# Six buffers instead of seven for the gathered expert rows

### What does this kernel compute?

```python
s_top, i_top = lax.top_k(s, PEER_TOPK)
...
def expert_block(args):                       # blocks of 128 tokens
    h_blk, i_blk, g_blk = args
    act = jax.nn.gelu(jnp.einsum('td,ted->te', h_blk, down[i_blk]), approximate=False)
    return jnp.einsum('te,ted->td', act * g_blk, up[i_blk])
...
x = x + gt2 * peer_ffn(...)
# second block, first layer: pooling mixer, then a gated MLP with a convolution
x = x + g1 * _pool_mixer(h, pool_w[j], pool_b[j], pool_scale[j])
x = x + g2 * _conv_ffn(_modulate(_rmsnorm(x, norm_w[i, 1]), sh2, sc2), ...)
```

### What does the change do?

The buffers are numbered 0 to 6 in `self.places`: 0 and 1 in `wring`, 2 the one at the old output columns, 3 to 6 the other `row` buffers. Number 2 is no longer given to a gathered row. The order is 0, 1, 3, 4, 5, 6 in turn, and step j waits for `pg_sum` of step j-6. The loads that follow into these places wait for the last step that used them: the pooling band (into number 2) for nothing, the pooling weights (number 3) for step 506 in place of 507, the first two MLP tiles for step 511 in place of 505 (number 1) and for step 510 in place of 511 (number 0).

```diff
@@ class Experts
         opens = [0] * early
         last, slot, back = [-len(opens) + n for n in range(len(opens))], [], []
         for j in range(self.ROWS):
-            n = min((n for n in range(len(opens)) if opens[n] <= j), key=lambda n: last[n])
+            n = min((n for n in range(len(opens)) if n != 2), key=lambda n: last[n])
             slot.append(n)
             back.append(last[n] if last[n] >= 0 else None)
             last[n] = j
         return slot, back
+
+    def final(self, n):
+
+        return max(j for j in range(self.ROWS) if self.slot[j] == n)
@@ class PoolMix, loads
-        po.wait_ge(*P.at("pg_sum", 506))
         e.dma_start(self.band, ...)
-        po.wait_ge(*P.at("pg_sum", 507))
+        po.wait_ge(*P.at("pg_sum", P.experts.final(3)))
         e.dma_start(self.pw, ...)
@@ class Tail, sy
-        firsts = {1: ("pg_sum", 505), 0: ("pg_sum", 511), 2: ("s_weight_free", 36), 3: ("s_weight_free", 37)}
+        firsts = {1: ("pg_sum", P.experts.final(1)), 0: ("pg_sum", P.experts.final(0)), 2: ("s_weight_free", 36), 3: ("s_weight_free", 37)}
```

### Where does the old version spend its time?

How to read it: one execution, slowest core, us unless ns; L and a number is a source line. 1 busy time by engine, 2 the same in 40 slices (tenths; PEclk the granted TensorE clock), 3 DMA queues, 4 the chain that set the end, 5 groups by cost and what they waited for, 6 DMA issues and landing times.

```text
span 3774.9 us, 59546 instructions
## 1 busy us (share of the span) xinstructions
PE 3334.5 (88%) x24177; PEld 1910.5 (51%) x24177; DVE 2409.5 (64%) x4781; ACT 1115.2 (30%) x2905; POOL 1014.4 (27%) x1021
## 2 busy tenths in 40 slices
PE   7998899899998876665557999999999998999998
PEld 4556666788876322121122333233368854468863
DVE  3865635687857767588777777763444147457765
ACT  2442212444422332333334334432222023410000
POOL 1024410345420333333332333332200000034442
PEclk8999999999999999778888999999999999999999
DMA  4157630000024999999999999999824421012233
GB/s 183 45 193 254 226 112 23 2 11 3 3 85 156 403 415 417 405 413 416 406 413 354 370 379 369 366 359 371 317 105 145 134 72 46 1 67 90 90 123 144
DMA packets 146412, 800.88 MB, mean 212 GB/s; under 512 B 13934, under 2 KB 33773, under 8 KB 62812
## 3 DMA queue, kind: packets, MB, share of 16 engines
q0 software_dynamic: 76048, 543.64, 36.5%
q1 hardware_dynamic: 68940, 251.34, 18.3%
q10 hardware_dynamic: 1152, 2.10, 0.1%
HBM read 794.92 MB, written 2.10 MB: 211 GB/s over the span
## 4 chain that ended last, share of the span: by engine, by line
PE 54%; DVE 12%; DMA 10%; ACT 4%; issue 1%; POOL 0%; DVEq 0%; ACTq 0%; POOLq 0%
PE bank L104 19%; PE bank L2705 8%; PE bank L3147 8%; DMA row<-in_experts,idxs 7%; PE bank L3163 4%; PE bank L4237 3%; DMA wring<-in_experts,idxs 3%; DVE row L2907 2%; PE bank L3939 2%; PE bank L2668 1%; PE bank L1108 1%; PE bank L1089 1%; DVE wring L2907 1%; PE bank L1880 1%; PE bank L1854 1%
## 5 line engine op out<-in xcount | busy, mean ns | idle before, releaser
L2705 PE MATMUL bank<-row,dg 64*64 64x512 f32 x2920 | 441.5, 693 | 197.5 <-ACT dg L2810 195.7
L2907 DVE CUSTOM_DVE_ANT_0 row<-row,bank 128x1024 f32<-128x1024 f32 x365 | 445.8, 1221 | 196.5 <-DMA row<-in_experts,idxs 159.2
L2974 POOL DMA_INDIRECT row<-in_experts,idxs x365 | 358.1, 981 | 723.8 <-PE bank L2705 679.0
L3147 PE MATMUL bank<-s_hid,wring 128*128 128x512 f32 x704 | 344.5, 616 | 0.0
L2705 PEld LDWEIGHTS bank<-row,dg 64*64 64x64 f32 x2920 | 98.7, 144 | 462.0 <-issue 460.8
L104 PE MATMUL bank<-hT,wring 128*128 128x256 f32 (+1 forms) x864 | 285.2, 490 | 3.1 <-ACT sq L898 3.0
L2801 ACT ACTIVATE act<-dots 128x2 f32<-128x2 f32 x256 | 51.9, 203 | 719.3 <-DVE dots L2907 704.4
L2705 PE MATMUL bank<-wring,dg 64*64 64x512 f32 x1176 | 176.5, 683 | 83.7 <-ACT dg L2810 82.2
L2974 POOL DMA_INDIRECT wring<-in_experts,idxs x147 | 144.8, 985 | 366.6 <-PE bank L2705 268.3
L3147 PEld LDWEIGHTS bank<-s_hid,wring 128*128 128x128 f32 x704 | 121.0, 189 | 221.0 <-issue 219.3
L2907 DVE CUSTOM_DVE_ANT_0 wring<-wring,bank 128x1024 f32<-128x1024 f32 x147 | 179.6, 1222 | 79.5 <-DMA wring<-in_experts,idxs 65.6
(11 more groups left out here) (731 smaller groups left out, 6378.8 us busy)
## 6 DMA issues: line engine op xcount, KB each, us to landing
wring<-in_ffn_up SPq DMA_DIRECT2D x66, 1024.0 KB, 4.8
wring<-in_ada_w SPq DMA_DIRECT2D x64, 1024.0 KB, 5.9
wring<-in_ffn_down SPq DMA_DIRECT2D x32, 704.0 KB, 4.0
wring<-in_ffn_w_down SPq DMA_DIRECT2D x20, 1024.0 KB, 6.1
wring<-in_w_in SPq DMA_DIRECT2D x7, 2048.0 KB, 7.9
wring<-in_peer_w_query SPq DMA_DIRECT2D x8, 1024.0 KB, 26.5
wring<-in_attn_w_qkv SPq DMA_DIRECT2D x3, 2048.0 KB, 7.7
row<-in_experts,idxs POOLq DMA_INDIRECT x365
```

The lines of the kernel that those rows point to most:

```text
L2705: ins = e.matmul(ks[t][64 * half:64 * half + 64, :], self.dg[u % 4][p, 0:64], row[p, 1024 + half * 512:1536 + half * 512], start=(x == 0), ...
L2907: e.tensor_tensor_reduce(row, row, P.pairs[0], 1.0, 0.0, MUL, ADD, self.dots[:, g % 2, x:x + 1]).then_inc(*V.up("pg_dot", j))
L2974: e.indirect_dma_start(self.places[r], None, P.i["experts"], bass.IndirectOffsetOnAxis(ap=idu[:, b, j % 128:j % 128 + 1], axis=0)).then_in ...
L3147: ins = pe.e.matmul(self.ku, w[:, c, j * 128:(j + 1) * 128], self.hid[:, :, c, :], start=(c == 0), stop=(c == 7))
```

### What were the times without the change?

| what | before |
|---|---|
| time, median of 3 runs | 3785.42 us (3785.0 to 3788.5) |
| profiled execution, its own time | 3776.86 us |
| its span in the profile | 3774.9 us |
| mean granted TensorE clock | 0.952 |
| TensorE / VectorE / ScalarE / GpSimd busy | 88% / 64% / 30% / 27% |
| gathers into `row` and `wring` buffers | 365 and 147, from 1197.55 us to 2705.3 us |
| read from HBM | 794.92 MB |

### What was expected?

The prediction took rows 0 to about 290 of the expert stage to be bound by the gathers, with TensorE setting the pace behind. It summed 3785.4 + 10 (hold-ups) + 2 (start) = 3797 us, range 3783 to 3830.

### What happened to the run time?

New time over old: 1.0064, so slower.

| what | before | after |
|---|---|---|
| time, median of 4 runs | 3785.21 us (3784.27 to 3788.5) | 3810.76 us (3802.46 to 3812.28) |
| ratio after / before | | 1.0064, 95% interval 1.005 to 1.0078 |
| span of the profiled execution | 3774.9 us | 3809.4 us |
| mean granted TensorE clock | 0.952 | 0.945 |
| VectorE's idle time that a gather ended | 224.8 us, 174 times | 324.5 us, 237 times |

The kernel became slower by 25.6 us in the medians; the ratio of the runs is 1.0064. The profiled executions stand 34.5 us apart, more than the medians, mostly since that of the kernel before, at 3776.86 us, lies 8 us under the median of its runs.

What follows compares the result with a forecast made beforehand.

Steps and rivals of the forecast that it cites:

- The main term: Expert stage, rows 0 to about 290: deep VectorE hold-ups with six buffers cost 5 to 20 us, likeliest 10.
- moments with an empty queue: Gather-bound rows: the DMA queue runs dry by an estimated 0.5 to 1 us at each deep hold-up.
- the expert steps up to about 290 are bound by the gathers: Expert stage, rows 0 to about 290: DMA engines busy without a break at 412 GB/s, 2.54 us a row; TensorE 60% busy.
- one buffer less takes its price there where buffers are held long: Expert stage: each gather is issued about 2.5 us later, which costs only where VectorE's selection work holds rows back.
- deep hold-ups of VectorE: Places in 290 rows where VectorE's selection work holds rows back: 10 to 20 estimated, 0.5 to 1 us each.
- at other places there is room: Gather-bound rows away from the deep hold-ups: enough gathers stay queued, so issuing one row later costs nothing.
- The price of a gather in the prediction: Expert stage: a 1 MiB load of other weights lands in 4.8 us (median); a gather's issue alone takes 0.95.
- the third gather's wait at the start: Start of the gathers: without the buffer given up, one row less is in hand, at most 2.5 us; 2 in the sum.
- the two weight loads which move at the end: After the last row: two loads move by a few rows, users come some 60 us later; counted as zero.
- gathers land fast enough for six buffers: Expert stage, strongest way to the other side: all engines stay fed at every hold-up, only the start remains, 3786 us.

### Why the prediction came out right

The time was forecast at 3797 us within 3783 to 3830, slower the likeliest; it is 3810.76. That one buffer less thins the stream of gathers was right. The main term was too small by half, and the way it was priced, by moments with an empty queue, was mostly wrong; the range was wide enough to hold the result all the same.

- *That the expert steps up to about 290 are bound by the gathers, and that one buffer less takes its price there where buffers are held long.* The first part is shown, the second in part only (next point). With all seven buffers in place but each released one step later the kernel took 3810.21 us, as with six; giving up another place took 3810.64 us. **The main cause of the 25.6 us is that fewer gathers are under way** (2.8 in place of 3.3 in the mean of steps 100 to 296): of the 34.4 us by which the profiled execution's last dot product is later, 23.0 come up in these steps, while the rate falls from 408 and 417 to 383 and 392 GB/s (1600 to 1800 us). The number under way puts all eight kernels in order, whatever makes it, with one step of 0.01 us the other way: seven buffers without VectorE's choice of experts 3.6 and 2.62 us a row, seven 3.3 and 2.68, six with a shorter hold 3.2 and 2.67, six without the choice 2.9 and 2.69, the three of 3810 us 2.8 and 2.78 to 2.79, five buffers 2.3 and 3.16.
- *That the queue runs dry by 0.5 to 1 us at each of 10 to 20 deep hold-ups of VectorE, likeliest 10 us together, and that at other places there is room.* This is the step that failed: those steps lost 23.0 us, and most of it is no empty queue. No DMA packet was under way for 5.7 us of them, against 1.7 us before, so 4.0 us more. The rest goes with a queue that is short and not empty: fewer than 16 packets were under way for 76 us, against 29 us before, and one row of the kernel after came 3.36 us behind the row ahead of it, with two other gathers under way when its own was issued. And there was no room elsewhere: with VectorE's choice of experts left out, six buffers still took 3777.0 us where seven took 3762.2, and lost 13.1 us in the same steps, with no moment without a packet in either (fewer than 16 of them for 42 us with six, 11 us with seven). The price of a gather in the prediction, 4.8 us for a load and 0.95 for the issue, was not too low: the quickest gather took 5.4 us with its issue.
- A sum by rounds puts the runs in order, but doesn't give their size. Six buffers go round in 6 x 2.54 = 15.2 us at the full rate, seven in 17.8, five in 12.7. A round needs at least the 5.4 us of the quickest gather and the time from a landing to the next gather into that buffer. By the trace's landings and issues, in steps 100 to 200 with six buffers, that time is 7.5 us in the mean, 9.4 at the 90th percentile and 11.1 at the longest: 12.9, 14.8 and 16.5 us for the round. There seven buffers would cover all of it, six cover all but the longest 8 of 100, five are short in the mean; the runs lost 0, 25 and 153 us. But by this sum six would lose only 3.7 us in these 100 steps, where the trace has 13.3; gathers that share the engines take longer than the quickest, 8.5 us in the median. So the sum is a floor.
- Where ScalarE made the weights of every step alone, the buffers were held 5.6 us in the mean of steps 100 to 200, and six were as fast as seven of the kernel before through steps 100 to 296; the whole kernel then took 3762.15 us. Seven buffers with single steps were not run.
- The Trainium skill ("DMA: Bandwidth & Descriptors", section "Anatomy of one DMA — SWDGE (gpsimd) path") gives a DMA from GpSimd about 2.0 us plus its bytes at 436 GB/s; for 1 MiB that is an estimate of 4.4 us. The traces have 5.4 us for the quickest gather from the start of its issue, and 4.5 us without the 0.95 us of GpSimd's instruction, close to that estimate; a round holds the issue too, so the 5.4 us decide.
- *That the third gather's wait at the start costs at most 2.5 us.* It was 3.4 us at step 8, a little over the bound. That one row less is in hand is a reason that fits; the third gather's own wait is not: with number 2 kept and number 6 given up that gather went out at once, and step 8 was 3.7 us late all the same.
- *That the two weight loads which move at the end cost nothing.* It holds: from the last dot product to the end it is 1058.9 us before and 1058.8 us after, and the release one step later, with these loads where they were, cost as much as the change.
- *That gathers land fast enough for six buffers, the way to 3786 us.* It did not come to pass. Through steps 100 to 296 it does once a buffer is held about 2 us less (5.6 in place of 7.5 us).
- Open: 6.6 us that the changed kernel loses after step 296, where TensorE sets the pace. With the release one step later it is 3.3 us; single executions can't settle what makes it.

### What carries over to other kernels?

Judge the number of buffers of a stream by a round: buffers times the time of one transfer at the full rate must at the very least cover the quickest transfer plus the time that a buffer is held. Covering the mean of it is not enough: six buffers covered it here, and the seventh was still worth 25 us; five did not, and the sixth was worth 129 us (one run). What the missing buffer costs doesn't come out of that sum; count the transfers under way, since the time of a row followed their number here, and don't price only the moments when none is. Read the rate beside the busy share to see the stream thin out. If a buffer has to be given up, first shorten the hold: freeing buffers step by step instead of two by two made up for it here.

### What did the runs show of the hardware?

The quickest gather of 1 MiB took 5.3 to 5.4 us from the start of its issue in the changed kernel and in all six experiments, so that by an estimate from it two in flight can't fill the DMA engines (1 MiB in 2.7 us against 2.54 us at 412 GB/s); with five buffers and 2.3 gathers under way in the mean a row took 3.16 us. The DMA share had only gone from 1.00 to 0.98 while the rate had fallen from 408 to 383 GB/s (1600 to 1700 us). In that stretch single packets of 8 KB took longer, 332 ns in the mean against 320; why is not shown. The granted clock of TensorE was lower there too, 0.70 against 0.79, with no price visible in the hold: from a step's dot product to the next gather into its buffer it was 6.8 us in the mean in steps 100 to 200 in both kernels.
